# Half the rows of one weight load on GpSimd's queue, in eight-row transfers behind short reads

## The diff under test

Load `("out", 2)` is cut by rows. SyncE still brings rows 64 to 127 of its slot. Rows 0 to 63 are issued by GpSimd as eight transfers of eight rows (64 KB each); ahead of each one GpSimd issues a read of 8 rows x 8 words of `table` into a new buffer, `few_rows`, that nothing reads. TensorE waits for both parts. GpSimd waits for its short reads before it goes on to the power.

```diff
+        few_rows = keep("few_rows", T)
...
+        POOL_LOAD = ("out", 2)
+        pool_rows_in, pool_few_in = sem("pool_rows_in"), sem("pool_few_in")
...
                 pieces = LAST_PIECES.get(n, ((landed[slot_of(n)], 0, cols),))
+                if (what, i) == POOL_LOAD:
+                    sp.dma_start(slot_cols(what, i, 0, cols)[T:P, :], dram[what][i, T:P, :]).then_inc(landed[slot_of(n)], 16)
+                    continue
...
+            what, i = POOL_LOAD
+            n = INDEX[POOL_LOAD]
+            pool.wait_ge(*freed(n - SLOTS - (n > JOIN)))
+            for at in range(0, T, 8):
+                nc.gpsimd.dma_start(few_rows[0:8, at:at + 8], dram["table"][0:8, 0:8]).then_inc(pool_few_in, 16)
+                nc.gpsimd.dma_start(slot_cols(what, i, 0, 2 * D)[at:at + 8, :], dram[what][i, at:at + 8, :]
+                                    ).then_inc(pool_rows_in, 16)
+            pool.wait_ge(pool_few_in, 16 * T // 8)
+
             pool.wait_ge(x2_var, 1)
...
                 pe.wait_ge(landed[slot_of(n)], landed_count(n))
+                if (what, i) == POOL_LOAD:
+                    pe.wait_ge(pool_rows_in, 16 * T // 8)
```

## What the kernel has to compute

```python
h = rms_norm(x, attn_norm)
q, k, v, f_logit, u, cv, cb, cc, g = split(h @ w_in)
y_a = forgetting_attention(q, k, v, f_logit, b_forget) @ w_proj_attn
y_b = multiscale_pool(u, pool_w, pool_scale) @ w_proj_pool
y_c = short_gated_conv(cv, cb, cc, conv_w) @ w_proj_conv
gates = sigmoid(g + b_gate)
x = x + (gates[0] * y_a + gates[1] * y_b + gates[2] * y_c) @ w_out   # w_out: 1024 x 1024
h = rms_norm(x, ffn_norm)
a, b = split(h @ w_gate_up)
x = x + (silu(a) * b) @ w_down
return rms_norm(x, final_norm)
```

## The kernel as it stood

| | |
|---|---|
| median of 3 runs | 236.44 us |
| the profiled execution | 236.41 us |
| its span on the slowest core (core 4) | 234.6 us |
| spans of the eight cores | 232.2 to 234.6 us |
| granted TensorE clock, all cores | 0.994 to 1.0 |
| PE, DVE, ACT, POOL busy | 193.0, 76.1, 56.5, 20.5 us |
| HBM read | 74.80 MB, 320 GB/s over the span |
| `out` loads | issued 81.1 to 93.3 us, landing a median of 36.1 us later |
| products with `out` | 132.2 to 139.35 us |

### Profiler output for the unedited kernel

The page is one execution under the profiler, slowest core; times in us unless marked ns, Lnnn a source line. Parts: engine busy times, 40 slices in busy tenths (PEclk is TensorE's granted clock), DMA queues, the critical chain, the costliest instruction groups (busy, mean ns, idle before and its releaser), DMA issues.

```text
span 234.6 us, 2480 instructions; the slowest of 8 cores (232.2 to 234.6 us)
## 1 busy us (share of the span) xinstructions
PE 193.0 (82%) x1001; PEld 97.3 (41%) x1001; DVE 76.1 (32%) x138; ACT 56.5 (24%) x97; POOL 20.5 (9%) x33
## 2 busy tenths in 40 slices
PE   0599999989999799999999889995758647556782
PEld 0477676336356588854453433331112212111221
DVE  0598855695067742044812311010001001000002
ACT  3876106421077624003430010300101001000002
POOL 7469220000000000000000000000000000000000
PEclk9999999999999999999999999999999999999998
DMA  7999999999999999999999999999999999999951
GB/s 198 295 305 355 338 328 351 330 338 334 355 330 338 345 344 328 321 332 341 337 334 338 341 344 346 348 332 345 344 346 335 328 325 336 342 331 348 292 186 45
DMA packets 11707, 75.23 MB, mean 321 GB/s; under 512 B 1312, under 2 KB 1696, under 8 KB 3888
## 3 DMA queue, kind: packets, MB, share of 16 engines
q1 hardware_dynamic: 11696, 75.07, 95.6%
HBM read 74.80 MB, written 0.26 MB: 320 GB/s over the span
## 4 chain that ended last, share of the span: by engine, by line
issue 39%; PE 36%; DMA 16%; ACT 2%; DVE 2%; POOL 2%; SPq 1%; POOLq 0%; ACTq 0%; DVEq 0%
PE bank L439 15%; DMA ring<-in_k 12%; DMA x_all<-in_x_rest 5%; PE bank L449 5%; PE bank L452 5%; PE bank L451 5%; PE bank L605 2%; POOL squares_sum L405 1%; ACT x_hi L730 1%; PE bank L623 1%; PE bank L635 1%; PE bank L470 1%; DVE w_lo L879 1%; ACT w_hi L745 1%; PE bank L647 1%
## 5 line engine op out<-in xcount | busy, mean ns | idle before, releaser
L439 PE MATMUL bank<-ring,h_t 128*64 128x512 f32 (+1 forms) x176 | 38.0, 566 | 12.8 <-DMA ring<-in_b 7.9
L439 PE MATMUL bank<-ring,win_t 128*64 128x512 f32 x128 | 28.6, 596 | 0.0
L439 PEld LDWEIGHTS bank<-ring,h_t 128*64 128x64 f32 x176 | 11.4, 136 | 37.9 <-issue 15.5
L706 PE MATMUL bank<-ring,hidden_t 128*64 128x512 f32 x76 | 18.7, 602 | 10.0 <-DMA ring<-in_down 9.9
L449 PE MATMUL bank<-w_hi,x_hi 128*128 128x512 f32 x32 | 14.1, 441 | 9.2 <-DVE w_lo L879 9.2
L1135 DVE SCALAR_TENSOR_TENSOR hidden<-bank,stat,silu 128x512 f32<-128x512 f32 (+1 forms) x3 | 2.1, 707 | 53.1 <-PE bank L439 53.1
L879 DVE SCALAR_TENSOR_TENSOR w_lo<-ring,x_all,w_hi 128x512 fp32r<-128x512 f32 x16 | 13.3, 857 | 11.7 <-ACT w_hi L745 11.7
L439 PEld LDWEIGHTS bank<-ring,win_t 128*64 128x64 f32 x128 | 8.7, 137 | 16.3 <-issue 16.2
L706 PEld LDWEIGHTS bank<-ring,hidden_t 128*64 128x64 f32 x76 | 5.2, 135 | 22.6 <-issue 20.5
L451 PE MATMUL bank<-w_lo,x_hi 128*128 128x512 f32 x32 | 13.4, 420 | 0.0
L449 PE MATMUL bank<-x_hi,w_hi 128*128 128x512 f32 x32 | 12.5, 392 | 1.1 <-DVE w_lo L879 1.1
(11 more groups left out here) (179 smaller groups left out, 240.5 us busy)
## 6 DMA issues: line engine op xcount, KB each, us to landing
ring<-in_gate SPq DMA_DIRECT2D x12, 1024.0 KB, 30.9
ring<-in_a SPq DMA_DIRECT2D x8, 1024.0 KB, 25.5
ring<-in_down SPq DMA_DIRECT2D x8, 1024.0 KB, 31.4
ring<-in_b SPq DMA_DIRECT2D x7, 1024.0 KB, 28.4
ring<-in_proj SPq DMA_DIRECT2D x5, 1024.0 KB, 34.5
ring<-in_qcb SPq DMA_DIRECT2D x4, 1024.0 KB, 19.9
ring<-in_cvcc SPq DMA_DIRECT2D x4, 1024.0 KB, 24.9
ring<-in_out SPq DMA_DIRECT2D x4, 1024.0 KB, 36.1
```

The lines of the kernel that those rows point to most:

```text
L439: mm = nc.tensor.matmul(banks[bank][half_rows(a), 0:width], lhs(k), slot_cols(what, k // 2, (k % 2 * 2 + a) * width, width), start=k == 0 ...
L706: mm = nc.tensor.matmul(banks[DOWN_BANK][half_rows(a), :], hidden_t[:, (2 * j + m) * T:(2 * j + m + 1) * T], slot_cols("down", j, m * D + ...
```

## Forecast, written ahead of the run

The prediction took DMA transfers as the bound, at 340 GB/s, with unchanged bytes and issues off the path. Rebalancing would remove the late engine's lag, shrinking TensorE's last waits by 0.5 to 1 us: 0.7 us off, 235.7 us, range 234.7 to 238.0.

## Timing with the edit

The kernel now needs 2.7% more time.

The kernel became slower: 243.04 us (median of 6 runs, 242.14 to 243.31) against 236.5 us for the kernel before (6 runs). The ratio is 1.0271, with a 95% interval of 1.0244 to 1.0298, that is 6.4 us. The profiled execution took 243.28 us; its slowest core is core 1, with a span of 241.5 us. The rows of before are of core 4, so core 4 is shown here too (239.7 us against 234.6).

The account below looks back on a forecast made before the run.

Parts of the forecast that it names:

- the transfers pace the kernel there: Where the load is cut: the sixteen DMA engines are fully used from early on, at 335 to 340 GB/s.
- TensorE's waits after 142 us are for weights: In feed-forward, TensorE waits for weights: 9.9 us for `down` and 7.9 us for `b`.
- GpSimd's issues and new waits are off the path: On GpSimd, 16 issues from around 90 us, at 2.2 us each, end by 126 us, before the products at 132.2 us.
- only the balance of the engines counts: In the transfer stream: bytes stay the same, 512 KB change queue, so the sum is about how engines share them.
- The rival that went with it, rows spread over all engines and no change: At the cut load: rows spread over all engines, no change at all; chance 0.22 for within 0.2%.
- eight-row transfers load eight engines and leave the other eight: At GpSimd's pieces of the load: eight rows give work to eight of the sixteen DMA engines at most.
- The byte sum: At the cut load: one half of the engines gets 64 KB each instead of 32; 32 KB are 1.5 us.
- short reads before the pieces do the steering: On GpSimd's queue: if short reads always take the other eight engines, one half gets the whole 512 KB.
- the one late engine may lie in the half that gets less work: At the end of the loads: the engine 1 to 2 us behind is relieved; 0.7 us off, 235.7 us.
- The strongest way to the other side: Late engine in the half getting more: feed-forward weights land 1.5 us later, 237.9 us; chance 0.33 for slower by over 0.2%.

Follow-up runs that it names:

- the first four experiments: Against the kernel before: two halves on SyncE 1.0093; only short reads added 1.0014; whole load on GpSimd 0.9996; one 64-row transfer on each queue 1.0063.

## Afterwards

### Why the prediction was wrong

The main cause is that the load was cut by rows, above all into pieces of eight rows; the move to GpSimd's queue costs nothing by itself. The trace shows two effects. (1) While transfers run that cover only a part of the rows, the whole stream is slow. With the engines fully busy it moved 241 GB/s instead of 334 from 118 to 130 us and 301 instead of 330 from 86 to 107 us, and at the 70th megabyte it was still 3.6 us late. (2) Transfers of eight rows set the sixteen DMA engines apart, into two groups of eight where it shows best; the last one then runs 5.2 us behind the middle one instead of 2.9 (by when the parts of a load landed near 218 us), for the rest of the kernel. Together that is 5.9 us of the 6.0 by which the median span grew, in a count that is good to about 1 us.

What isolates them: the whole load on GpSimd in one transfer of 128 rows cost nothing (ratio 0.9996). One load cut into two 64-row halves, both on SyncE, cost 0.9% with no software queue in use; one 64-row half on each queue cost 0.6%. The load cut by columns, with eight-row pieces on GpSimd, had the groups and no doubled packets and cost 1.4% (without short reads) and 1.5% (with them); with sixteen rows to a piece it had no groups and cost 0.65%, about as much as its smaller packets took longer. So the groups by themselves cost about 0.8% and two 64-row halves 0.6%, and the other 1.3% (give or take 0.7) of the change's 2.7% comes from having both. The traces show where: with rows 0 to 63 in one transfer the second slow stretch lasted 6 us and the 70th megabyte came 1.4 us late, with eight pieces it lasted 10 to 12 us and the 70th megabyte came 3.6 us late. And the queue counts once the load is in pieces: the same eight-row pieces cost 1.2% on SyncE and 2.7% on GpSimd. Why is open; that GpSimd's pieces arrive 30 us ahead of the other half and set the engines apart before it comes is a reading that no run isolates.

Point by point:

- That the transfers pace the kernel there, and that TensorE's waits after 142 us are for weights: right. The engines' share stayed at 1.00, and a late stream came through to the end nearly in full.
- That GpSimd's issues and new waits are off the path: right, and cheaper than allowed for. An issue took 0.52 us, not 2.2; all were out by 92 us on core 4, and the next power on GpSimd came at 143 us.
- That with the bytes the same only the balance of the engines counts: this is the step that failed. It took the 340 GB/s of the stream as given, whatever rows a transfer covers, and gave a lower rate no term. The rows that it rested on were all of 128-row loads. The measured rate was 241 GB/s from 118 to 130 us, and this term, left out of the sum, is the larger one: 3.6 us. The rival that went with it, rows spread over all engines and no change, was wrong for the same reason: one 64-row transfer on each queue, with no groups, still cost 0.6%.
- That eight-row transfers load eight engines and leave the other eight: borne out by the gap after the eighth of the sixteen parts in which a load lands; with sixteen rows to a piece the gap is gone. The byte sum gave 64 KB more on one group than on the other, 3.1 us at 21 GB/s; the gap with the load cut by columns was 3.0 us, and 1.8 us in the change itself. The traces name no engine, so that the same eight carry all pieces is inferred from this gap. That short reads before the pieces do the steering was wrong: without them the groups and the time were the same.
- That the one late engine may lie in the half that gets less work, so that its lag goes and the kernel gains 0.7 us: nothing of it shows. In all eight cores the last of a load's sixteen parts landed later, 8.1 to 10.4 us after the first for the load near 218 us, against 2.2 to 6.7 us before.
- The strongest way to the other side, each weight 1.5 us later and 237.9 us in all, had the right sign and came near the second effect alone (2.3 us). The measured 243.04 us lies 5 us above the range.

On the first effect, the Trainium skill's page "SBUF — State Buffer", section "Door 1: The DMA port swizzle (why `[64,N]` ≈ `[32,N]`)", says that DMA bandwidth depends on how many of sixteen ports the rows reach, and that 64 rows of one half reach eight of them. By that rule sixteen engines share eight entrances during a half-row transfer; the traces agree, with packets of 600 ns against 309 ns and 228 against 343 GB/s when both halves came on SyncE. No run here shows the ports themselves, nor tells slow writes from slow reads: a half-row transfer also reads one half of the load's bytes in HBM.

On the second, the Trainium skill's page "DMA: Bandwidth & Descriptors", section "Why a DMA increments its semaphore by 16 and not by 1", says that a transfer goes over the largest number of engines, up to sixteen, that divides its outer sizes, and that on the software queue a number under sixteen is taken as neighbouring engines from a round-robin cursor. The groups agree with the first part, as they came with eight rows and not with sixteen. If the cursor moved on by eight for each piece, the pieces without short reads would have evened out; measured were two groups and the full cost, and the measurement decides.

### What to carry to other kernels

Leave a load whole: 128 rows in one transfer. Two 64-row halves cost 0.6 to 0.9% here, a cut by columns with sixteen rows to a piece 0.65%, and eight-row pieces 1.2 to 2.7%. In a stream that keeps the DMA engines fully busy, look at the GB/s beside the share, and at how far the sixteen parts of one load lie apart: the last part is what the consumer waits for, and a gap made once stays. A whole load issued by GpSimd cost nothing here; pieces on its queue cost more than the same pieces on SyncE's. And a price found for one form of a cut holds for that form: the prices here did not add up.

### What the hardware showed besides

- After the second dip the stream ran faster than the kernel before did anywhere: 422 GB/s from 130 to 134 us on core 4 against 332 in the kernel before, with no 8 KB packet over 450 ns, where a fifth took more than that in the steady state. Of the 3 us that the second dip cost on the median, 0.7 us came back up to the 44th megabyte. Why the steady rate is lower was not tried.
- A transfer on GpSimd's queue passes the backlog of SyncE's: the whole 1 MB load landed 12.0 us after its issue there, and its neighbours on SyncE took 35.0 us.
- The granted clock differed from run to run (0.87 on the cores of a pair in some, 0.99 in others), and it does show in the time: in the kernel before, on the chip of the first four experiments, cores granted about 0.87 spanned a median of 236.0 us and those above 0.97 one of 233.9 us, about as much as the smaller effects here. Between cores above 0.97 alone, the same order stands: 0.0 us more for the whole load on GpSimd, 0.3 for the short reads, 2.0 for one 64-row transfer on each queue, 2.5 for two halves on SyncE.
